# Gather of six blocks' expert outputs moved beside the last block, and a one-hot product for the last block's rows

### What does this kernel compute?

```python
def hier_moe(h, ...):
    ...                                   # one group of 4, then 2 of its 4 experts for each token
    combine = jnp.sum(jax.nn.one_hot(expert_id, N_EXPERTS, dtype=jnp.float32) * w[..., None], axis=1)
    a = jnp.einsum('td,edf->tef', t, w_gate)
    u = jnp.einsum('td,edf->tef', t, w_up)
    hidden = jax.nn.silu(a) * u * combine[..., None].astype(t.dtype)
    out = jnp.einsum('tef,efd->td', hidden, w_down)
...
        h = rmsnorm(x, ffn_norm[i]) * (1.0 + sc2) + sh2
        x = x + g2 * hier_moe(h, ...)
# what follows layer 0 is an rmsnorm of x, what follows layer 1 a layer_norm of x
```

### Which lines change?

The fetch of the first six blocks' rows no longer waits for the seventh: the seventh block's rows in DRAM are first filled with zeros, and the fetch is issued when the sixth block's store has landed and the weights of step 26 are split. Its four adds stand in VectorE's order between `make(26)` and `make(27)`. The seventh block's gated rows stay in SBUF; a one-hot matrix, four tiles of 128 by 128, is built from the block's token numbers, and eight float32 products of 128 by 512 bring each row to its token in PSUM, from where VectorE adds it to x. In layer 0 ScalarE squares each half tile behind its add. In layer 1 there are no squares; VectorE takes `bn_stats` of each half tile behind its add, and `hybrid_norm` only aggregates them.

```diff
@@ -445,13 +444,11 @@
                 if kind == "rms":
-                    then(nc.vector.tensor_reduce(ms[:, :, 0], g.squares[:, :, :squares], AX, ALU.add))
+                    then(nc.vector.tensor_reduce(ms[:, :, 0], g.squares[:, :, :pieces], AX, ALU.add))
                     then(nc.vector.tensor_scalar(mean[:], ms[:, :, 0], 1.0 / D, EPS, ALU.mult, ALU.add))
                     for t in range(TILES):
-                        for half in range(2):
-                            then(nc.vector.bn_stats(stat[:, t, half], g.x[:, t, half * D // 2:(half + 1) * D // 2]))
-                        then(nc.vector.bn_aggr(ms[:, t], stat[:, t]))
+                        then(nc.vector.bn_aggr(ms[:, t], g.stat[:, t, :pieces]))
                     then(nc.vector.tensor_scalar(mean[:], ms[:, :, 1], LN_EPS, None, ALU.add))
@@ -1267,7 +1266,11 @@
         gu_got, dn_got, rows_in, fetched = g.gu_got, g.dn_got, g.rows_in, g.fetched
+        hot, token = rows[:, BLOCKS_ % 2, :SEQ].rearrange("p (t n) -> p t n", n=P), s.sb("token", [P, 1])
+        sums = [x for bank in (turned[:].rearrange("p (u k) n -> p u (k n)", u=HALVES), risen) for x in (bank[:, 0], bank[:, 1])]
         out_stored = [s.sem(f"out_stored{u}") for u in range(2)]
+        cleared, zeros_out, spread, hot_done = s.sem("cleared"), s.sem("zeros_out"), s.sem("spread"), s.sem("hot_done")
+        landed, order = s.sem("landed"), s.sem("order")
         rows_turned, h_rounded, h_split = s.sem("rows_turned"), s.sem("h_rounded"), s.sem("h_split")
@@ -1312,6 +1315,8 @@
                     load_dn(n)
+                sp.wait_ge(cleared, 1)
+                sp.dma_start(out_dram[(BLOCKS_ - 1) * P:], out_rows[:, 1]).then_inc(zeros_out, 16)
                 for n in range(STEPS):
@@ -1319,7 +1324,6 @@
                         store(n // PER_GROUP - 1)
-                store(BLOCKS_ - 1)
@@ -1343,6 +1347,7 @@
+                nc.gpsimd.memset(out_rows[:, 1], 0.0).then_inc(cleared, 1)
                 for n in range(STEPS):
@@ -1351,8 +1356,10 @@
                         fetch_rows(b)
+                pool.wait_ge(zeros_out, 16)
                 for u in range(2):
-                    pool.wait_ge(out_stored[u], 16 * ((BLOCKS_ + 1 - u) // 2))
+                    pool.wait_ge(out_stored[u], 16 * (BLOCKS_ // 2))
+                pool.wait_ge(gu_split, QUARTERS * (STEPS - 1) - 1)
                 for t in range(TILES):
@@ -1414,6 +1421,15 @@
                 lower(STEPS - 1)
+                pe.wait_ge(hot_done, 1)
+                for i in range(HALVES * TILES):
+                    half, t = i // TILES, i % TILES
+                    if t == 0:
+                        pe.wait_ge(gated, HALVES * (BLOCKS_ - 1) + half + 1)
+                    if i >= len(sums):
+                        pe.wait_ge(added, i - len(sums) + 1)
+                    nc.tensor.matmul(sums[i % len(sums)], hot[:, t], out_rows[:, (BLOCKS_ - 1) % 2, half * BANK:(half + 1) * BANK],
+                                     start=True, stop=True).then_inc(spread, 1)
@@ -1455,13 +1471,15 @@
                         round_rows(n // PER_GROUP + 1)
-                act.wait_ge(lowered, STEPS)
-                for t in range(TILES):
-                    act.wait_ge(added, t + 1)
-                    if t:
-                        act.wait_ge(squared, t)
-                    nc.scalar.activation(g.hT[:, :2].rearrange("p k n -> p (k n)"), g.x[:, t], ACT.Square,
-                                         accum_out=g.squares[:, t, 0:1]).then_inc(squared, 1)
+                if layer == 0:
+                    act.wait_ge(lowered, STEPS)
+                    for i in range(HALVES * TILES):
+                        half, t = i // TILES, i % TILES
+                        act.wait_ge(added, i + 1)
+                        if i:
+                            act.wait_ge(squared, i)
+                        nc.scalar.activation(g.hT[:, 0], g.x[:, t, half * BANK:(half + 1) * BANK], ACT.Square,
+                                             accum_out=g.squares[:, t, half:half + 1]).then_inc(squared, 1)
@@ -1487,6 +1505,8 @@
                         dve.wait_ge(out_stored[b % 2], 16 * (b // 2))
+                    elif b == 1:
+                        dve.wait_ge(zeros_out, 16)
                     for half in range(HALVES):
@@ -1502,11 +1522,26 @@
                         gate(n // PER_GROUP - 1)
+                    if n == STEPS - 2:
+                        v.tensor_copy(token[:], at.token[:, BLOCKS_ - 1:]).then_inc(order, 1)
+                        dve.wait_ge(order, 1)
+                        for t in range(TILES):
+                            last = v.tensor_scalar(hot[:, t], g.iota[:], float(t * P), token[:], ALU.add, ALU.is_equal)
+                        last.then_inc(hot_done, 1)
+                        for t in range(TILES):
+                            dve.wait_ge(fetched[t], 16 * layer + 16)
+                            v.tensor_tensor(g.x[:, t], g.x[:, t], raw[:, 0].rearrange("p k n -> p (k n)")[:, t * D:(t + 1) * D],
+                                            ALU.add).then_inc(landed, 1)
                 gate(BLOCKS_ - 1)
-                for t in range(TILES):
-                    dve.wait_ge(fetched[t], 16 * layer + 16)
-                    v.tensor_tensor(g.x[:, t], g.x[:, t], raw[:, 0].rearrange("p k n -> p (k n)")[:, t * D:(t + 1) * D],
-                                    ALU.add).then_inc(added, 1)
+                dve.wait_ge(landed, TILES)
+                for i in range(HALVES * TILES):
+                    half, t = i // TILES, i % TILES
+                    piece = g.x[:, t, half * BANK:(half + 1) * BANK]
+                    dve.wait_ge(spread, i + 1)
+                    v.tensor_tensor(piece, sums[i % len(sums)], piece, ALU.add).then_inc(added, 1)
+                    if layer == 1:
+                        dve.wait_ge(added, i + 1)
+                        v.bn_stats(g.stat[:, t, half], piece)
```

More of the change, by code:

```diff
@@ L393, in scalar, with normed @@
             self.keep(act, range(3 * self.halves))
-def normed(nc, g, name, kind, squares=None, rows=None, rows_dram=None, rows_out=None, early_loads=None, route_w=None, logits=None):
+def normed(nc, g, name, kind, pieces, rows=None, rows_dram=None, rows_out=None, early_loads=None, route_w=None, logits=None):
     SHIFT, FACTOR = 0, 1
@@ L404, in normed @@
         factor = g.mod[:, FACTOR]
-        stat = s.sb("stat", [P, TILES, 2, 6])
         ms, rstd, mean = s.sb("ms", [P, TILES, 2]), s.sb("rstd", [P, TILES]), s.sb("mean", [P, TILES])
@@ L3273, in mla @@
         into = EarlyWeights(nc, "mla_in", pieces_of(a["mla_w_in"], LOW // 2, range(KD), lambda t, c: low[:, t, c]), (raw[:, 0], raw[:, 1]))
-        normed(nc, g, "mla_norm", "rms", squares=1, early_loads=into.load)
+        normed(nc, g, "mla_norm", "rms", pieces=D // BANK, early_loads=into.load)
         project_rows(nc, g, "mla_in", g.hT, KD, into,
@@ L3356, in moe @@
                 nc.sbuf_tensor(f"{name}_normed", [P, TILES, D], F32) as normed_rows:
-            normed(nc, g, f"moe_norm{layer}", "rms", squares=D // HALF, rows=normed_rows, rows_dram=rows_dram, rows_out=rows_out,
+            normed(nc, g, f"moe_norm{layer}", "rms", pieces=D // HALF, rows=normed_rows, rows_dram=rows_dram, rows_out=rows_out,
                    early_loads=early_loads, route_w=a["moe_w_route"][layer], logits=logits)
@@ L3377, in early_loads @@
                     sp.dma_start(raw[:, n], a["w_in"][IN_ORDER[n]]).then_inc(w_in[n], 16)
-            normed(nc, g, "hybrid_norm", "ln", early_loads=early_loads)
+            normed(nc, g, "hybrid_norm", "ln", pieces=D // BANK, early_loads=early_loads)
             hybrid_in(nc, g, "hybrid_in", a["w_in"], a["mu"], a["conv_w"], a["conv_b"], pT, conv, raw, w_in, early)
```

### What did one profiled run look like?

One profiled execution on the slowest core, in us unless ns is written; L12 is line 12 of the kernel. 1 busy time (PEld: TensorE's weight loads), 2 busy tenths in 40 slices (PEclk: granted clock), 3 DMA queues, 4 the chain that ended last, 5 costly groups with the idle time before them and its releaser, 6 DMA issues. The chain is left out here.

```text
span 3390.3 us, 44997 instructions
## 1 busy us (share of the span) xinstructions
PE 2957.6 (87%) x15363; PEld 2406.6 (71%) x15363; DVE 2412.0 (71%) x3969; ACT 1319.3 (39%) x2282; POOL 825.0 (24%) x604
## 2 busy tenths in 40 slices
PE   7989969995798699969679777888879999999996
PEld 4886756665777466637456666888868888888885
DVE  3757765656587666469868568789867777777778
ACT  2325435443564244322422232555523333333332
POOL 0001100120021002200022023666623443344431
PEclk9999979997899799979789878999989999999998
DMA  6861369975105689722000122365488888888885
GB/s 263 320 246 31 136 234 366 346 285 190 64 0 188 254 349 349 265 86 83 10 29 3 67 81 74 95 208 180 127 288 323 318 314 331 318 313 330 325 324 193
DMA packets 221122, 703.79 MB, mean 208 GB/s; under 512 B 21771, under 2 KB 100619, under 8 KB 202019
## 3 DMA queue, kind: packets, MB, share of 16 engines
q1 hardware_dynamic: 174022, 480.47, 39.2%
q0 software_dynamic: 46944, 221.27, 17.8%
HBM read 645.54 MB, written 56.13 MB: 207 GB/s over the span
## 5 line engine op out<-in xcount | busy, mean ns | idle before, releaser
L503 PE MATMUL peer_chunks_low<-peer_chunks_down_hi,peer_chunks_bent_hi 128*128 128x512 f32 x768 | 300.8, 392 | 4.2 <-DVE peer_chunks_bent_lo L3116 3.6
L505 PE MATMUL peer_chunks_low<-peer_chunks_down_hi,peer_chunks_bent_lo 128*128 128x512 f32 x768 | 300.7, 392 | 0.0
L504 PE MATMUL peer_chunks_low<-peer_chunks_down_lo,peer_chunks_bent_hi 128*128 128x512 f32 x768 | 300.5, 391 | 0.0
L2988 POOL DMA_INDIRECT peer_chunks_got_up<-in_peer_u_rows,peer_rows_at x128 | 209.9, 1640 | 331.8 <-DVE peer_chunks_got_up L3120 306.9
L503 PE MATMUL peer_chunks_risen<-peer_h_hi,peer_chunks_up_hi 128*128 128x384 f32 x640 | 216.5, 338 | 4.1 <-DVE peer_chunks_up_lo L3097 4.0
L505 PE MATMUL peer_chunks_risen<-peer_h_hi,peer_chunks_up_lo 128*128 128x384 f32 x640 | 215.4, 337 | 0.0
L504 PE MATMUL peer_chunks_risen<-peer_h_lo,peer_chunks_up_hi 128*128 128x384 f32 x640 | 215.0, 336 | 0.0
L3097 DVE TENSOR_TENSOR peer_chunks_up_lo<-hT,peer_chunks_up_hi 128x1024 fp32r<-128x1024 f32 x80 | 97.9, 1224 | 130.7 <-ACT peer_chunks_up_hi L3049 130.2
L2994 POOL DMA_INDIRECT peer_chunks_got_down<-in_peer_v,peer_rows_at x128 | 131.6, 1028 | 228.4 <-DVE mod L3132 222.0
L503 PEld LDWEIGHTS peer_chunks_low<-peer_chunks_down_hi,peer_chunks_bent_hi 128*128 128x128 f32 x768 | 144.6, 188 | 37.0 <-issue 8.9
L3132 DVE SCALAR_TENSOR_TENSOR mod<-peer_chunks_got_down,peer_chunks_shares,mod 128x1024 f32<-128x1024 f32 x128 | 163.9, 1280 | 4.3 <-DVE peer_chunks_shares L3125 1.2
(11 more groups left out here) (674 smaller groups left out, 8483.6 us busy)
## 6 DMA issues: line engine op xcount, KB each, us to landing
moe_raw<-in_moe_gate_up SPq DMA_DIRECT2D x32, 2048.0 KB, 9.4
hT<-in_peer_v SPq DMA_DIRECT2D x128, 512.0 KB, 5.4
hT<-in_peer_u SPq DMA_DIRECT2D x112, 512.0 KB, 7.0
fox_o<-in_side_w SPq DMA_DIRECT2D x80, 512.0 KB, 5.8
peer_w<-peer_ahead_stage SPq DMA_DIRECT2D x24, 1024.0 KB, 7.2
peer_chunks_weights<-peer_w SPq DMA_DIRECT2D x128, 192.0 KB, 5.5
mla_o<-in_side_w SPq DMA_DIRECT2D x40, 512.0 KB, 5.3
moe_raw_dn<-in_moe_down SPq DMA_DIRECT2D x16, 1024.0 KB, 8.9
```

The costliest lines, as they stand in the source:

```text
L503: nc.tensor.matmul(out, l_hi, r_hi, start=start, stop=False)
L504: nc.tensor.matmul(out, l_hi, r_lo, start=False, stop=False)
L505: return nc.tensor.matmul(out, l_lo, r_hi, start=False, stop=stop)
L2988: pool.indirect_dma_start(got_up[:, c % GOT], None, a["peer_u_rows"], bass.IndirectOffsetOnAxis(ap=rows_at[:, c:c + 1], axis=0)).then_inc( ...
```

### What were the times without the change?

| | before |
|---|---|
| median of 3 runs | 3382.6 us (3380.06 to 3397.57) |
| the profiled execution: own time, span | 3392.09 us, 3390.3 us |
| TensorE busy, VectorE busy, share of the span | 87%, 71% |
| mean granted TensorE clock | 0.933 |
| layer 0: last gate product starts, `mla_norm` starts on VectorE | 768.76, 784.87 us |
| layer 1: last gate product starts, `hybrid_norm` starts on VectorE | 1441.98, 1458.29 us |
| layer 1: sixth block's store issued | 1417.9 us |
| layer 1: last transposes, TensorE's weight load starts | 1434.27 us |

### Faster or slower?

Run time stayed within half a per cent, down by 0.33%.

| | before | after |
|---|---|---|
| median | 3384.36 us (16 runs, 3378.94 to 3399.77) | 3375.26 us (16 runs, 3369.67 to 3386.57) |
| ratio of the times | | 0.9967, 95% interval 0.9956 to 0.9978 |
| profiled execution: own time, span | 3392.09, 3390.3 us | 3375.21, 3373.3 us |
| layer 0: last gate's start to the next norm's first operation | 16.11 us | 9.73 us |
| layer 1: last gate's start to the norm's mean | 23.11 us | 13.97 us |

The account below looks back on a forecast made before the run. The prediction took each expert layer's end as a serial chain the next norm waits for; 8.0 us (layer 1) + 5.4 (layer 0) - 2.2 (new wait) gave about 11 to 12 us saved, so 3371 us, range 3363 to 3380.

Parts of the forecast that it names:

- The end of layer 1 falls from 23.1 to 15.1 us: Last gate product to the norm's mean: VectorE's eight halves at 1.5 us bound it, 15.1 us in place of 23.1.
- Layer 0 is bound by TensorE's 0.88 us a product and saves about 5.4 us: Last lowering to last square: about 10.4 us where the table has 16.1, less 0.3 us of stage change.
- The early fetch holds back make(27): Before step 27's transposes: early adds end near 1435.2, make(27) stands behind them, about 1.1 us given back in each layer.
- The sum: Whole kernel: 8.0 + 5.4 - 2.2, a gain of about 11 to 12 us.
- its ends: Ends of the two expert layers: 8.0 us saved in layer 1 and about 5.4 us in layer 0.
- its hold: Wait of make(27) behind the early adds: about 1.1 us in each layer, 2.2 us in the sum.
- The forecast way to the other side: Early fetch collides with weight loads or starts later, holds make(27) 10 us a layer: 3391 us; slower by over 0.5%, chance 0.06.

### Why was the prediction right, and which price it left out?

The measured change is 11.2 us (7.4 to 14.9), and the forecast was a gain of 11 to 12 us. In absolute terms 3371 us were forecast, from a median of 3382.6, and the median came out at 3375.26. The main cause of the gain is that the fetch of the first six blocks' rows no longer stands, with the last block's store ahead of it, behind the last block. The fetch and its four adds took 10.7 us in the kernel before. With this early fetch alone undone, and all else of the change kept, the kernel took 1.0007 times as long as the one before (0.9984 to 1.0031), and the two layers' ends were 11.2 and 10.9 us longer than with the change.

**The end of layer 1 falls from 23.1 to 15.1 us.** Right in kind, and low in size: 13.97 us. VectorE does bound it, as forecast, but an add and its statistic take 1.32 us together and not 1.5. An add's record is 0.67 us and a statistic's 0.69; the statistic starts 0.04 us behind the add's end, but the next add starts 0.08 us before the statistic's record ends. So adding up durations and hand-overs overstated the eight pairs by about 1.4 us, while the first add, after half a gate and the first one-hot product, started 2.04 us behind the gate's start and not 1.75. The Trainium skill, "VectorE: DVE Perf Modes", section on the TRN2 errata, gives (N + 151) / 0.96 ns for a float32 tensor_tensor, 691 ns at 512 columns; the trace agrees for an add that waits first (0.69 us).

**Layer 0 is bound by TensorE's 0.88 us a product and saves about 5.4 us.** The bound is right: the adds followed each other every 0.86 us, each waiting 0.17 us for its product. The saving was 6.38 us (16.11 to 9.73): the last square ended 9.4 us behind the gate's start, where 10.4 were forecast.

**The early fetch holds back make(27), VectorE's last product ahead of TensorE's last transposes, and gives back about 1.1 us in each layer.** It does, with 1.42 and 1.77 us: the sixth gate to the seventh went from 25.4 to 26.85 and 27.21 us. Here the prediction's own numbers don't give its 1.1: adds that end at 1435.2 and 0.48 us of make(27) against 1434.27 are 1.4 us. And the fetch started 7.5 us after the store's issue, where 6.7 were assumed. With the adds moved behind make(27) the stretch is 25.44 us in both layers again.

**The sum missed one term.** The zero fill, a store of 512 KB ahead of the blocks' loads, stands nowhere in it. Each expert layer's first block is the only one in which a wait for weights moves the gate (those of blocks two to six follow at 37.58 us in every trace), and there the store costs time: 57.1 and 57.4 us from the first load to the first gate without it, 60.0 and 60.4 us with it, 64.7 and 65.2 us with four. That is 1.6 us a store by the last three, and up to 3.0 us by the step of the first. The clearing of the tile on GpSimd (0.95 us) that goes with it is not seen to cost anything: with the store issued later and the clearing left where it was, the stretch took 57.48 and 57.08 us, as in the kernels with neither. The Trainium skill, "DMA: Bandwidth & Descriptors", section "Issuing engines are not separate DMA queues", says that transfers of all engines run on the same 16 DMA engines and interleave. The traces agree in so far as loads that don't depend on the store came later behind it; both are issued by SyncE here, so sharing across issuing engines isn't tested. An estimate: 512 KB at 350 GB/s, the rate from 1380 to 1410 us in the profile before, are 1.5 us.

**The total.** By the traces: 6.4 + 9.1 us gained at the ends, 3.2 lost to the hold, 3.2 to 5.9 lost at the starts, 6.4 to 9.1 us net. The ratio says 7.4 to 14.9 us. The two overlap; 2 to 5 us of the central value are not assigned. So it is partly luck that the forecast meets the measured centre: its ends were 2.1 us too cautious, its hold 1.0 us too small, and the starts were left out. The two profiled executions differ by 17.0 us, but that pair is no account of the change: they are 5.1 us apart where the first layer's blocks start, ahead of where the change acts, and 6.1 us of the rest come up in the last large stage, which isn't changed.

**Two rivals.** Moving the statistics out of the norm, 5.7 us of VectorE's work, was worth only 1.8 us of time, since without them the adds wait for the one-hot products anyway: put back alone, they brought layer 1's end from 13.97 to 15.79 us. And a warmer TensorE is not seen to carry the gain: in the kernel before, with 16 idle products behind the last gate, the granted clock ahead of the next stage was 0.65 in place of 0.50 and the ratio 0.999 (0.9964 to 1.0016). That ratio alone leaves room for some us; but the kernel with the fetch late again, which keeps the one-hot products, has no gain either.

**The forecast way to the other side**, the early fetch colliding with weight loads and holding the last step by 10 us, did not come: the first of its adds started 4.3 to 4.5 us after the first fetch's issue, as in the kernel before. The Trainium skill, "DMA: Bandwidth & Descriptors", section "Anatomy of one DMA", fits a DMA issued from GpSimd as 2.0 us plus its bytes at 436 GB/s. An estimate from that page is 3.2 us for 512 KB. The trace agrees: without the 0.94 us of the instruction, its 4.3 us are 3.4.

### What carries over to other kernels?

A reduction over results that come block by block through DRAM need not wait for the last block: fetch all others beside it and bring the last one over on the chip, and the store, its landing and the fetch leave the chain (10.7 us for the fetch and adds alone here; 6.4 and 9.1 us net at the two ends, since the product that brings the last block over takes their place). Then look at both places that such a move touches: put the early adds behind the engine's own work that somebody waits for (1.4 and 1.8 us here), and keep preparatory stores out of the stretch in which an engine waits for loads (1.6 to 3.0 us a store here). Each of the two moves gave its stretch back in the traces; the whole time of neither could be told from the change's, and they were not run together.

### What did the runs show of the hardware?

Back to back on VectorE, adds from PSUM and batch statistics of 128x512 float32 repeated every 1.32 us, though their records of 0.67 and 0.69 us add up to 1.36: each add starts 0.08 us before the record of the statistic ahead of it ends. A store of 512 KB landed after 2.6 us behind the last block of the kernel before, where no weight loads ran, after 6.5 and 6.6 us behind its sixth block, and after 10.4 and 9.7 us ahead of the blocks' weight loads in the kernel after. The stretch from the norm's mean to the first projection's first result took 21.4 to 23.7 us over the eight traces of nearly the same instructions, with TensorE's granted clock between 0.50 and 1.00 in its parts; 16 idle products ahead of it did not move it out of that range (22.1 us).
